# A fused attention and MLP layer on eight cores: the MLP's down product three pairs behind its up product, and another order of the last norm

### What is the reference?

```python
def rmsnorm(x, g):
    inv = lax.rsqrt(jnp.mean(x * x, axis=-1, keepdims=True) + EPS)
    return x * inv * g

def conv_ffn(h, w_up, conv_w, conv_b, w_down):      # h: (1, 2048, 1024), D_FF = 2816
    u = h @ w_up                                    # 1024 -> 2 * 2816
    up = jnp.pad(u, ((0, 0), (2, 0), (0, 0)))
    c = conv_b
    for i in range(3):
        c = c + up[:, i:i + S] * conv_w[i]
    a, g = c[..., :D_FF], c[..., D_FF:]
    return (jax.nn.gelu(a, approximate=True) * g) @ w_down

...
    x = x + rmsnorm(mix, post_attn_g)               # mix: the output projection
    h = rmsnorm(x, pre_ffn_g)
    y = conv_ffn(h, w_up, conv_w, conv_b, w_down)
    x = x + rmsnorm(y, post_ffn_g)
```

### Which lines change?

`down` is issued three pairs behind up instead of two, so that the stream of weights has another order: units `a` and `g` of a fourth pair come ahead of the first `down`. The first seven up units have a bank each (banks 0 to 6), after that three banks take turns; each of the four banks that `down` uses is zeroed just ahead of the first products that go into it. VectorE empties the banks of pair i + 1 before the convolution of pair i, into three buffers instead of two, and the split middle result has four buffers instead of three. In all three norms ScalarE takes the logarithm straight from the sums in PSUM (scale and bias hold the mean and epsilon), and VectorE computes the mean after it, for the refining step alone. At the end VectorE adds the squares of three of the four banks, so that four summing matmuls stand where there were eight; a logarithm of one column right after the last gelu has its function table loaded there; and all four pairs of columns are scaled and added on VectorE, in order, and stored in order.

```diff
@@ -1383,15 +1383,16 @@
     HEAD_TILES = [(h, t) for h in range(H) for t in range(NT)]
     NA = len(HEAD_TILES)
+    BEHIND = 3
     STREAM = [("out", j) for j in range(KD)]
-    for i in range(NF + 2):
+    for i in range(NF + BEHIND):
         if i < NF:
             STREAM += [("a", i), ("g", i)]
-        if i >= 2:
-            STREAM.append(("down", i - 2))
+        if i >= BEHIND:
+            STREAM.append(("down", i - BEHIND))
     AT = {unit: n for n, unit in enumerate(STREAM)}
     NU = len(STREAM)
-    PARTS, US = 6, 3
+    PARTS, US, MIDS = 6, 3, 4
     EARLY = 5
     TOGETHER = 3
     OUT_BANK = (0, 1, 2, 3, 4, 5, 0, 1)
@@ -1424,13 +1425,14 @@
         inv = m.sb("inv", [P, 3, Q])
         h_hi = m.sb("h_hi", [P, KD, Q], F32R)
         h_lo = m.sb("h_lo", [P, KD, Q], F32R)
-        u_sb = m.sb("u", [P, 2, 2, Q])
+        u_sb = m.sb("u", [P, 3, 2, Q])
         conv = m.sb("conv", [P, 2, 2, OWN])
         act_sb = m.sb("gelu", [P, 2, OWN])
         mid = m.sb("mid", [P, 2, OWN])
-        m_hi = m.sb("m_hi", [P, 3, OWN], F32R)
-        m_lo = m.sb("m_lo", [P, 3, OWN], F32R)
+        m_hi = m.sb("m_hi", [P, MIDS, OWN], F32R)
+        m_lo = m.sb("m_lo", [P, MIDS, OWN], F32R)
         zero = m.sb("zero", [P, P], F32R)
+        eps, seen = m.sb("eps", [P, 1]), m.sb("seen", [P, 1])
         banks = c["banks"]
         ps_s, ps_o, ps_t = banks[:, 0:SCORES], banks[:, 5:7], banks[:, 7]
         ps_y, ps_sum = banks[:, 3:7], banks[:, 7]
@@ -1456,16 +1458,15 @@
         u_done, tap0_done, taps_done, gelu_done = m.sem("u_done"), m.sem("tap0_done"), m.sem("taps_done"), m.sem("gelu_done")
         mid_done, m_hi_done, m_lo_done = m.sem("mid_done"), m.sem("m_hi_done"), m.sem("m_lo_done")
         y_copied, y_squared, y_summed = m.sem("y_copied"), m.sem("y_squared"), m.sem("y_summed")
-        y_scaled, y_added, y_pool, stored = m.sem("y_scaled"), m.sem("y_added"), m.sem("y_pool"), m.sem("stored")
+        y_scaled, y_added, y_gathered, stored = m.sem("y_scaled"), m.sem("y_added"), m.sem("y_gathered"), m.sem("stored")
         y_done, x_gathered = m.sem("y_done"), m.sem("x_gathered")
         half_of = lambda h: slice(h % 2 * HD, (h % 2 + 1) * HD)
         next_a = lambda i: AT["a", i + 1] if i + 1 < NF else NU
         def up_bank(r):
-            if r == KD + 3:
-                return banks[:, 6, 0:Q]
-            return banks[:, (r if r < KD + 3 else r - 1) % US, 0:Q]
+            n = r - KD
+            return banks[:, n if n < 7 else (n - 7) % US, 0:Q]
         with nc.Block() as block:
             @block.sync
@@ -1508,11 +1509,8 @@
                     sp.wait_ge(w_lo_done, n - RAWS + 1)
                     source = {"out": dram["w_out"], "a": dram["w_a"], "g": dram["w_g"], "down": dram["w_down"]}[kind][j]
                     sp.dma_start(raw[:, n % RAWS], source).then_inc(w_in[n % RAWS], 16)
-                for n, i in enumerate((0, 2, 1, 3)):
-                    if i == 1:
-                        sp.wait_ge(y_pool, 2)
-                    else:
-                        sp.wait_ge(y_added, n + 1 if n < 2 else n)
+                for i in range(4):
+                    sp.wait_ge(y_added, i + 1)
                     sp.dma_start(dram["out"][:, 2 * i:2 * i + 2], x1[:, 2 * i:2 * i + 2, HALO:]).then_inc(stored, 16)
                 sp.wait_ge(stored, 64)
@@ -1524,13 +1522,8 @@
                 pool.wait_ge(made, 2)
                 nc.gpsimd.memset(zero[:].bitcast(F32), 0.0).then_inc(made, 1)
                 pool.wait_ge(made, 3)
-
-                pool.wait_ge(y_copied, 4)
-                pool.wait_ge(inv_step, 9)
-                nc.gpsimd.tensor_tensor(mix[:, 2:4, 0:OWN], mix[:, 2:4, 0:OWN], spread(inv[:, 2, 0:OWN], 2), ALU.mult).then_inc(y_pool, 1)
-                pool.wait_ge(y_pool, 1)
-                nc.gpsimd.tensor_tensor(x1[:, 2:4, HALO:], x1[:, 2:4, HALO:], mix[:, 2:4, 0:OWN], ALU.add).then_inc(y_pool, 1)
-
+                nc.gpsimd.memset(eps[:], EPS).then_inc(made, 1)
+                pool.wait_ge(made, 4)
             @block.scalar
             def _(act):
                 for u in range(NA):
@@ -1562,10 +1555,12 @@
                     if j + 1 < KD:
                         highs(PARTS + j + 1)
+                act.wait_ge(made, 4)
+
                 def root(i):
                     n = OWN if i == 2 else Q
-                    act.wait_ge(mean_done, i + 1)
-                    nc.scalar.activation(inv[:, i, 0:n], mean[:, 0:n], ACT.Ln).then_inc(root_done, 1)
+                    act.wait_ge(summed if i < 2 else y_summed, i + 1 if i < 2 else 1)
+                    nc.scalar.activation(inv[:, i, 0:n], ps_sum[:, 0:n], ACT.Ln, scale=1.0 / D, bias=eps[:, 0:1]).then_inc(root_done, 1)
                     act.wait_ge(root_done, 2 * i + 1)
                     nc.scalar.activation(inv[:, i, 0:n], inv[:, i, 0:n], ACT.Exp, scale=-0.5).then_inc(root_done, 1)
@@ -1586,7 +1581,7 @@
                     if i >= 2:
                         act.wait_ge(mid_done, i - 1)
                     tap = tap_sb[:, (e * NF + i) * 4:(e * NF + i) * 4 + 4]
-                    nc.scalar.activation(conv[:, i % 2, e], u_sb[:, i % 2, e, 2:2 + OWN], ACT.Identity,
+                    nc.scalar.activation(conv[:, i % 2, e], u_sb[:, i % 3, e, 2:2 + OWN], ACT.Identity,
                                          scale=tap[:, 2:3], bias=tap[:, 3:4]).then_inc(tap0_done, 1)
                 def gelu(i):
@@ -1594,12 +1589,14 @@
                     if i >= 2:
                         act.wait_ge(mid_done, i - 1)
                     nc.scalar.activation(act_sb[:, i % 2], conv[:, i % 2, 0], ACT.Gelu_apprx_tanh).then_inc(gelu_done, 1)
+                    if i == NF - 1:
+                        nc.scalar.activation(seen[:], eps[:], ACT.Ln)
                 def mid_high(i):
                     act.wait_ge(mid_done, i + 1)
-                    if i >= 3:
-                        act.wait_ge(unit_done, AT["down", i - 3] + 1)
-                    nc.scalar.activation(m_hi[:, i % 3], mid[:, i % 2], ACT.Copy).then_inc(m_hi_done, 1)
+                    if i >= MIDS:
+                        act.wait_ge(unit_done, AT["down", i - MIDS] + 1)
+                    nc.scalar.activation(m_hi[:, i % MIDS], mid[:, i % 2], ACT.Copy).then_inc(m_hi_done, 1)
                 act.wait_ge(taps_in, 16)
                 for i in range(NF):
@@ -1711,6 +1708,7 @@
                 def root(i):
                     n = OWN if i == 2 else Q
+                    dve.wait_ge(root_done, 2 * i + 1)
                     nc.vector.tensor_scalar(mean[:, 0:n], ps_sum[:, 0:n], 1.0 / D, EPS, ALU.mult, ALU.add).then_inc(mean_done, 1)
                     dve.wait_ge(root_done, 2 * i + 2)
                     refine(nc, dve, inv[:, i, 0:n], mean[:, 0:n], part[:, 0:n], inv_step, 3 * i)
@@ -1760,11 +1758,13 @@
                 def up(i, e):
                     n = AT["ag"[e], i]
                     dve.wait_ge(unit_done, n + 1)
-                    nc.vector.tensor_tensor(u_sb[:, i % 2, e], up_bank(KD + 2 * i + e), inv[:, 1], ALU.mult).then_inc(u_done, 1)
+                    if i >= 3:
+                        dve.wait_ge(tap0_done, 2 * (i - 3) + e + 1)
+                    nc.vector.tensor_tensor(u_sb[:, i % 3, e], up_bank(KD + 2 * i + e), inv[:, 1], ALU.mult).then_inc(u_done, 1)
                 def taps(i, e):
                     tap = tap_sb[:, (e * NF + i) * 4:(e * NF + i) * 4 + 4]
-                    out, u = conv[:, i % 2, e], u_sb[:, i % 2, e]
+                    out, u = conv[:, i % 2, e], u_sb[:, i % 3, e]
                     dve.wait_ge(tap0_done, 2 * i + e + 1)
                     nc.vector.scalar_tensor_tensor(out, u[:, 1:1 + OWN], tap[:, 1:2], out, ALU.mult, ALU.add).then_inc(taps_done, 1)
                     dve.wait_ge(taps_done, i * 4 + 2 * e + 1)
@@ -1779,13 +1779,17 @@
                 def mid_low(i):
                     dve.wait_ge(m_hi_done, i + 1)
-                    nc.vector.tensor_tensor(m_lo[:, i % 3], mid[:, i % 2], m_hi[:, i % 3].bitcast(F32), ALU.subtract).then_inc(m_lo_done, 1)
-
+                    nc.vector.tensor_tensor(m_lo[:, i % MIDS], mid[:, i % 2], m_hi[:, i % MIDS].bitcast(F32), ALU.subtract).then_inc(m_lo_done, 1)
+
+                for e in range(2):
+                    up(0, e)
                 for i in range(NF):
-                    up(i, 0)
+                    if i + 1 < NF:
+                        up(i + 1, 0)
                     lows(min(NU, AT["a", i] + PARTS))
                     taps(i, 0)
-                    up(i, 1)
+                    if i + 1 < NF:
+                        up(i + 1, 1)
                     lows(min(NU, AT["a", i] + PARTS + 1))
                     taps(i, 1)
                     product(i)
@@ -1793,20 +1797,22 @@
                     mid_low(i)
                 lows(NU)
+                dve.wait_ge(y_squared, 2)
+                nc.vector.tensor_tensor(all_squares[:, :, 0:OWN], square[:, 0:2, 0:OWN], square[:, 2:4, 0:OWN], ALU.add).then_inc(y_gathered, 1)
```

(49 more changed lines are left out.)

### Where does the old version spend its time?

One profiled execution on the slowest core, in us unless ns is written; L12 is line 12 of the kernel. 1 busy time (PEld: TensorE's weight loads), 2 busy tenths in 40 slices (PEclk: granted clock), 3 DMA queues, 4 the chain that ended last, 5 costly groups with the idle time before them and its releaser, 6 DMA issues. The chain is left out here.

```text
span 702.4 us, 15004 instructions; the slowest of 8 cores (693.9 to 702.4 us)
## 1 busy us (share of the span) xinstructions
PE 631.2 (90%) x4661; PEld 599.6 (85%) x4661; DVE 449.9 (64%) x806; ACT 314.6 (45%) x563; POOL 100.4 (14%) x150
## 2 busy tenths in 40 slices
PE   3888798999898999999798999996889999999992
PEld 3678797989897989999687989995789999999991
DVE  4378637786757587764812224667588777787845
ACT  5455314144142333412164666554366555555532
POOL 1032232323222313224100000000000000000001
PEclk9999889999999999999889999998999999999997
DMA  8686672333332422115399999662257666655301
GB/s 236 200 287 171 138 225 73 119 98 110 77 113 75 114 73 80 61 47 123 99 211 222 203 221 225 205 193 66 60 166 221 184 182 184 183 188 189 99 1 60
DMA packets 58364, 101.51 MB, mean 145 GB/s; under 512 B 21328, under 2 KB 40976, under 8 KB 55920
## 3 DMA queue, kind: packets, MB, share of 16 engines
q1 hardware_dynamic: 58288, 100.55, 52.5%
HBM read 83.80 MB, written 16.47 MB: 143 GB/s over the span
## 5 line engine op out<-in xcount | busy, mean ns | idle before, releaser
L1235 PE MATMUL all_banks<-all_parts,window_x_parts 128*128 128x260 f32 x768 | 111.0, 294 | 3.6 <-ACT all_raw L978 3.6
L141 PE MATMUL all_banks<-last_h_hi,all_parts 128*128 128x258 f32 x352 | 101.7, 289 | 9.7 <-DVE last_h_lo L1736 6.7
L1235 PEld LDWEIGHTS all_banks<-all_parts,window_x_parts 128*128 128x128 f32 x768 | 103.2, 199 | 4.0 <-issue 3.9
L143 PE MATMUL all_banks<-last_h_hi,all_parts 128*128 128x258 f32 x352 | 100.1, 284 | 0.0
L142 PE MATMUL all_banks<-last_h_lo,all_parts 128*128 128x258 f32 x352 | 100.0, 284 | 0.0
L1694 DVE TENSOR_TENSOR all_parts<-all_raw,all_parts 128x1024 fp32r<-128x1024 f32 x69 | 84.0, 1217 | 6.0 <-ACT all_parts L1553 5.9
L1857 PE MATMUL all_banks<-last_scratch,all_parts 128*128 128x258 f32 x256 | 79.1, 396 | 0.0
L1541 ACT ACTIVATE last_scratch<-all_banks,attention_negF 128x258 f32<-128x258 f32 x128 | 60.2, 477 | 39.2 <-PE all_banks L1843 31.3
L141 PEld LDWEIGHTS all_banks<-last_h_hi,all_parts 128*128 128x128 f32 x352 | 67.8, 193 | 10.3 <-issue 10.3
L141 PE MATMUL all_banks<-window_x_parts,all_parts 128*128 128x256 f32 x256 | 74.7, 292 | 1.5 <-DVE own_out L470 1.5
L1161 DVE SCALAR_TENSOR_TENSOR attention_fox_top<-all_banks,kv_negF,attention_fox_top 128x258 f32<-128x258 f32 x120 | 56.5, 481 | 29.9 <-PE all_banks L1331 22.0
(11 more groups left out here) (247 smaller groups left out, 1454.5 us busy)
## 6 DMA issues: line engine op xcount, KB each, us to landing
all_raw<-w_a SPq DMA_DIRECT2D x22, 512.0 KB, 3.7
all_raw<-w_g SPq DMA_DIRECT2D x22, 512.0 KB, 3.9
all_raw<-w_down SPq DMA_DIRECT2D x22, 512.0 KB, 3.6
all_parts<-k_parts SPq DMA_DIRECT2D x21, 512.0 KB, 7.9
all_raw<-w_own SPq DMA_DIRECT2D x10, 512.0 KB, 9.7
v_all<-all_raw SPq DMA_DIRECT2D x16, 260.0 KB, 2.1
window_x_block<-xT SPq DMA_DIRECT2D x4, 1024.0 KB, 7.0
all_raw<-xT SPq DMA_DIRECT2D x4, 1024.0 KB, 7.1
```

The costliest lines, as they stand in the source:

```text
L141: nc.tensor.matmul(out, w_hi, x_hi, start=start, stop=False)
L143: return nc.tensor.matmul(out, w_lo, x_hi, start=False, stop=stop)
L1235: i = nc.tensor.matmul(ps_v[:, e, 0:VH], x[:, b % 2, k, t * P:(t + 1) * P], w[:, k, e * VH:(e + 1) * VH], start=first, stop=last)
```

### How long did it take before?

| | before |
|---|---|
| time, median of 2 runs (lowest, highest) | 711.7 us (704.49, 718.9) |
| time of the profiled execution | 703.92 us |
| span of the profiled core, the slowest of 8 (693.9 to 702.4 us) | 702.4 us |
| PE busy | 631.2 us (90%) |
| DVE busy | 449.9 us (64%) |
| ACT busy | 314.6 us (45%) |
| POOL busy | 100.4 us (14%) |
| DMA | 101.51 MB, mean 145 GB/s |

### What happened to the run time?

The kernel needs nearly the same time, 0.39% less.

The changed kernel takes 0.9961 of the time before, with a 95% interval of 0.9946 to 0.9976: about 2.7 us of 704 us are gained, where the forecast had 10.2. The ratio compares undisturbed runs of both; over all runs the median is 703.62 us, against 706.79 us for the kernel before timed beside it.

The account below looks back on a forecast made before the run. The prediction took the MLP to be bound by TensorE. Gains of 5.4 us (MLP start), 1.0 (two earlier norms) and 3.8 (tail) sum to 10.2 us off 703.9 us: 694 us predicted, range 688 to 701.

Parts of the forecast that it names:

- The step that failed: MLP from 515 to 685 us: TensorE busy all the time with the same matmuls, so no gain expected.
- The early table load: In the tail's chain: the logarithm's function table load no longer counts there, 1.28 us gained.
- The clock: MLP start, 502 to 515 us: 60 matmul records at mean clock 0.77, priced at 0.119 us each.
- The start of the MLP: From 498 to 515 us: 8.4 us lost before the change, 3 us left as loss, gain 5.4 us.
- the 3 us left for the wait on weights and the low clock: MLP start: loss expected to stay, as the third pair's second half needs weights split after the norm and three emptyings.
- The norms: The two earlier norms: each loses the mean step ahead of the logarithm, 0.5 us, together 1.0 us gained.
- The end behind the last down: Tail chain: summing matmuls 1.1 us, mean step 0.6, table load 1.28, multiplies 0.8; together 3.8 us gained.
- The rival named in the prediction: MLP: VectorE splits weights late, PE stands 1.3 us in each of 19 pairs, 718 us; no separate chance given.

### Why was the prediction wrong?

The main cause: the change made the last down wait for its input. TensorE stood 4.10 us ahead of it on every core, and then ran it at a mean granted clock of 0.50 to 0.63 (1.00 before), in 4.90 us (median) where it took 2.71. These 6.3 us eat most of the 9.3 us that the change gains elsewhere (4.8 us up to the end of the next-to-last down, 0.5 in the first norm, 4.0 behind the last down). The 3.0 us that are left by this account lie within the interval of the measured ratio, 0.9961 (0.9946 to 0.9976), about 2.7 us. With the wait taken away by leaving out the last pair's convolution, gelu and product, and the table load moved behind ScalarE's last step, the ratio was 0.9849 (0.9799 to 0.9900), about the whole forecast; the traces of that kernel account for 9.1 us of the 10.2.

- **The step that failed**: "There the change keeps the same matmuls, so I expect nothing from it", said of the MLP from 515 to 685 us because TensorE was busy in all of it while VectorE and ScalarE had idle time. While pairs follow one another the change made no wait there; at the last one it did. VectorE works in program order, and a pair ahead means that the last g unit's bank is emptied in the middle of the pair before it. Behind that emptying VectorE then had the rest of the pair before, three weight splits and all of the last pair, 12.4 us, against 8.6 us of TensorE's downs. Before it was 4.0 us against 5.7. The third pair of distance gave TensorE 2.9 us more work to hide behind, but the chain behind the last up product grew by 8.4 us, of which 1.5 us are the table load. With the last pair emptied in its own turn alone, the wait fell from 4.10 to 2.25 us and the ratio to 0.9916 (0.9882 to 0.9951). The long stretch itself was not quite free either. At a granted clock of 1.00 and with TensorE busy throughout, the down matmuls started 119.9 ns apart where it had been 117.9 (the up matmuls 119.4 for 119.3), on every core of the changed kernel and of all its variants. That is by estimate 1.0 us over the 21 downs of 24 matmuls ahead of the last. Why is open: no run here separates the edits that could do it.
- **The early table load was counted as free.** The forecast took 1.28 us off the end and did not look at where the load went: between the last gelu and the next step of the same pair, in the chain that the last down waits for. With the load moved behind ScalarE's last step of the MLP, the wait fell from 4.10 to 2.58 us and the ratio was 0.9924 (0.9891 to 0.9958). The load gained 1.28 us at the end and gave 1.5 us back ahead of it.
- **The clock.** The sum priced the start of the MLP at 0.119 us a matmul, the price at full clock, and the clock there was 1.00 where it had been 0.77. That a new wait would lower it again at the end was not seen. The last down's 4.90 us against 2.71 are 2.2 us of the loss; without the wait it took 2.76.
- **The start of the MLP was right.** The first seven up units with a bank each took away two waits of 3.0 and 2.6 us; the forecast had 5.4 us for the start and 0.5 for the second norm, which falls into it, and by the MLP's 241st matmul 6.0 us were gained (34.9 us behind the first, where it was 40.8; medians of the cores). By the end of the next-to-last down 4.8 us of them were left (197.6 to 192.8); the slower down matmuls account for about 1 us of the difference. Of the 3 us left for the wait on weights and the low clock, the trace shows 1.5 us, in two waits on weights, at full clock.
- **The norms were right in size**: from the mean (before) or the logarithm (now) that opens the chain to its last refining step, start to start, each of the two earlier norms takes 2.17 us instead of 2.63 and 2.64.
- **The end behind the last down was right in its total, and in part by luck**: 13.4 us instead of 17.4, so 4.0 gained against 3.8. The logarithm starts 0.1 us behind the sums instead of 1.9 us, 1.8 us gained against 1.9 counted. The multiplies and adds together take 4.9 us instead of 5.6 (the first two multiplies 1.29 instead of 3.19), 0.7 us against the 0.8 counted. The sums end 2.9 us behind the start of the last matmul instead of 3.7, so 0.8 us against 1.1. And the stores, now spread out, end 2.7 us behind the last add instead of 3.5 (medians): 0.8 us that the forecast did not have.
- **The rival named in the prediction**, VectorE making TensorE stand in each of 19 pairs, did not come: PE was busy in all of the 162.5 us from 515 to 677.5 us. The same engine made TensorE stand once, in the last pair, where the downs that were left ran out first.

With both repairs, the load moved and the last pair emptied in its own turn, the ratio was 0.9876 (0.9823 to 0.9928), and the last down took 2.84 us at full clock. The wait was still 0.77 us, and no run here takes out the rest of it with all the work kept.

On the table load, the Trainium skill ("ScalarE: Activation LUTs", section "What ACT_TABLE_LOAD costs") gives about 1.28 us for the load and about 1.38 us more for a drain. The traces agree on the first, 1.28 us; of the second they show nothing here, as the load starts 0.02 us behind the gelu's end and the next activation 0.01 us behind the load. The measurement decides: a switch cost this chain 1.3 us, and 0.2 us for the one-column activation that asked for it.

### What carries over to other kernels?

Work that is moved a round ahead in a software pipeline has to be checked at the last round by itself: list what stands in each engine's program order behind the last product, and set its sum against the work that is left to hide it. Idle time averaged over the steady stretch says nothing about that. An early table load costs nothing only in an idle stretch of its engine that no one waits for, which is found from the chain behind the next semaphore and not from the engine's busy share. A gain at one end of a stage has to be followed to the other: here the 4.8 us that were gained up to the next-to-last down were lost again at the last one.

### What did the runs show of the hardware?

A wait costs more than its length when it lowers TensorE's clock, and the price was not the same on all cores. After the 4.1 us of the changed kernel the last down took 4.21 to 5.05 us on the eight cores, at a mean granted clock of 0.50 to 0.63. After 2.58 us, with the table load moved behind ScalarE's last step, it took 2.82 and 2.83 us on two cores at 1.00, and 4.09 to 5.05 us on the other six at 0.50 to 0.67; after 2.25 us, with the last pair's banks emptied in its own turn, 2.83 to 2.85 us on seven cores at 1.00, and 4.20 us on one at 0.63. After 0.77 us, with both edits, it took 2.83 to 2.85 us at 1.00 on all eight. Between the kernels with one edit each, a wait shorter by 0.3 us came with a last down shorter by 1.3 us in the median (4.16 to 2.83), which the sum of durations on the chain would not have told.
